# Feed-forward tail: how the last two groups' down-projections are shared between accumulation banks

## The chip, the cores and the metric

The kernel runs on one core of a Trainium2 chip. The metric is the device time of one execution in microseconds (us), lower is better. Engine names in what follows: PE is TensorE (matmuls; its weight loads are listed as PEld), DVE is VectorE, ACT is ScalarE, POOL is GpSimd, and SP is SyncE, which issues the DMAs. Each engine runs its own instructions in the order in which they are written, and the engines wait for each other on semaphores.

## The reference

One encoder block over x of 1024 rows and 1024 columns. A mixer (attention and a gated delta rule) comes first; the change lies in the second half, the feed-forward, of which this is the core:

```python
h = rms_norm(x, g_pre_ffn)
u = causal_depthwise_conv(h @ w_up, ffn_conv_w) + ffn_conv_b      # w_up: 1024 x 5632, conv of width 3 along the rows
gate, val = jnp.split(u, 2, axis=-1)                              # 2816 channels each
y = (jax.nn.gelu(gate, approximate=True) * val) @ w_down          # w_down: 2816 x 1024
return x + rms_norm(y, g_post_ffn)
```

All of it is float32. The kernel gets float32 precision from TensorE by splitting both operands of a product into a high and a low part and adding three products: high by high, high by low, low by high. The last line is the important one for this study: the RMS norm needs a whole row of y, so nothing of a row can be written out before the last channel has been added to it.

## The kernel before

The 2816 channels of the feed-forward are worked off in 11 groups of 256 channels (FG = 11), numbered 0 to 10. For each group PE first makes the up-projections of gate and value (`ups`: four results of 48 matmuls and two banks each), ACT and DVE apply the convolution, the GELU and the product, ACT rounds the product to its high part (`y_hi`, L1924) and DVE subtracts to get the low part (`low_part`, L1985). Then PE multiplies y by that group's 256 rows of w_down (`down`). PE is one group behind itself here: step g does the up-projections of group g and then the down-projection of group g - 1, so that the elementwise work of group g is done while PE runs the down-projection.

The down-projection of one group has 16 results: 8 row tiles t of 128 rows, times 2 halves of 512 columns. Each is one PSUM bank (`sums`, four banks in turn, `ps_dn[:, j % 4]`), filled by 6 matmuls: 2 channel blocks k, 3 products each. DVE then adds the bank to the running sum `acc` in SBUF (`accumulate`, L1973; the trace calls that buffer h_t). The semaphore s_dn counts finished banks and s_acc counts banks that were added; PE may reuse a bank when s_acc says that DVE has added it.

Steps 1 to 9 are a hardware loop. Step 10, `step(FG - 1, True)`, is written out: PE does the up-projections of group 10 and `down(10)`, the down-projection of group 9. After it comes `down(FG)`, the down-projection of group 10, the last. Its y lies in the buffers of the up weights (so the trace names f_w_hi and f_w_lo where y stands), and its first matmul waits for s_ylo, that is for both low parts of the last y, and for the weights.

In step 10 DVE does, behind the convolutions, the 16 accumulations of `down(10)` one after the other, with the products (L1995) after the 4th and 7th of them and the low parts after the 10th and 13th.

Then comes the finish, row tile by row tile, on four engines. For tile t: DVE adds the two banks of `down(FG)`; ACT squares and sums the row (L1947); DVE turns the sum into a mean (L2058); POOL raises it to the power -0.5 (L2074); DVE scales the row (L2008, `finish`); POOL adds the residual (L1817; for the last two tiles DVE does that); SP stores the tile. The code of the two engines that alternate is:

```python
for t in range(T + 1):                       # DVE
    if t < T: accumulate both halves of tile t
    if t >= 1: finish(t - 1)                 # waits for POOL's power of tile t - 1, then L2008
    if t < T: wait for ACT's sum of tile t, then L2058
for t in range(T):                           # POOL
    wait for L2058 of tile t, then L2074
    if 1 <= t < T - 1: residual(pool, t - 1) # L1817
```

So POOL adds the residual of tile t - 1 while DVE is due to scale tile t.

Of the kernel before, what the change touches and what calls it, by code (L numbers as in the profile page):

```python
# [20 lines left out]
P = 128  # L21
# [3 lines left out]
ALU = mybir.AluOpType  # L25
# [6 lines left out]
T = S // P  # L32
KD = D // P
HALF = 512
# [1681 lines left out]
FG = FT // 2  # L1716


def ffn_block(nc, io, kept):
# [4 lines left out]
    with ExitStack() as ctx:  # L1724
# [4 lines left out]
        h_t, raw, s_raw, ps_dn = kept.h_t, kept.stage, kept.s_stage, kept.sums  # L1729
# [5 lines left out]
        conv = sb("f_conv", [P, 4, S])  # L1735
# [10 lines left out]
        last = sb("f_last", [P, 2, 3])  # L1746
# [9 lines left out]
        s_whi, s_wlo = sem("f_whi"), sem("f_wlo")  # L1756
# [12 lines left out]
        GATE, VALUE, DOWN = 0, 1, 2  # L1769
# [9 lines left out]
        def n_down(g):  # L1779
            return 3 * g + 2  # L1780

        LAST_DOWN = n_down(FG) - 2

        def steps(eng, step):
            with eng.Fori(1, FG - 1) as g:
# [6 lines left out]
        def dn_w(part, kind):  # L1792
            return (w_hi, w_lo)[part][:, kind].rearrange("p (k n) -> p k n", k=2)

        def y_of(part, last):
            if last:
                return (w_hi, w_lo)[part][:, VALUE].rearrange("p (c s) -> p c s", c=2)
            return (y_hi, y_lo)[part][:]
# [85 lines left out]
        @block.scalar  # L1884
        def _(act):
            def split(n, kind, slot, loads):
                act.wait_ge(s_raw[slot], 16 * loads)
                act.copy(w_hi[:, kind], raw[:, slot]).then_inc(s_whi, 1)  # L1888

            def first(n, q, ct):  # L1890
                act.wait_ge(s_pair, n + 1)
                act.activation(conv[:, q], ps_up[:, q % 2], ACT.Identity, bias=taps[:, bass.ds(ct + NT, 1)],  # L1892
                               scale=taps[:, bass.ds(ct + (FTAPS - 1) * 2 * FT, 1)]).then_inc(s_first, 1)

            def step(g, last, lead=False):
                if not lead:
                    act.wait_ge(s_dn, g * 16 - 15)
                    split(n_down(g), DOWN, 0, g * 2 + 1)
                    act.wait_ge(s_prod, 2 * g)
                for c in range(2):  # L1900
                    first(4 * g + c, c, g * 2 + c)
                for c in range(2):
                    act.wait_ge(s_conv, 4 * g + c + 3)
                    act.activation(conv[:, c], conv[:, c], ACT.Gelu_apprx_tanh).then_inc(s_gelu, 1)
                if not last:
                    act.wait_ge(s_pair, 4 * g + 2)
                    split(n_gate(g + 1), GATE, 0, 2 * g + 2)
                else:
                    act.wait_ge(s_pair, 4 * g + 2)
                    split(LAST_DOWN, GATE, 0, 2 * FG)  # L1910
                if not lead:
                    act.wait_ge(s_ylo, 2 * g)
                for c in range(2):
                    first(4 * g + 2 + c, 2 + c, g * 2 + (c + FT))
                if not last:
                    act.wait_ge(s_pair, 4 * g + 4)
                    split(n_value(g + 1), VALUE, 1, g + 2)
                for c in range(2):
                    act.wait_ge(s_prod, 2 * g + c + 1)
                    if last:  # L1920
                        act.wait_ge(s_pair, 4 * g + 4)
                    elif not lead:
                        act.wait_ge(s_dn, 16 * g + 1)
                    act.copy(y_of(0, last)[:, c], conv[:, 2 + c]).then_inc(s_yhi, 1)  # L1924

            def h_hi_part(part, k):
                act.copy(h_hi[:, k, OTHERS[part]], h_t[:, k, OTHERS[part]]).then_inc(s_hhi, 1)

            y_flat = ps_dn[:, 0:2].rearrange("p a b -> p (a b)")
            split(1, GATE, 0, 1)  # L1930
            act.activation(last_y, y_flat, ACT.Square, accum_out=last[:, 0, 0:1]).then_inc(s_lsq, 1)
            for k in range(KD):
                h_hi_part(0, k)
            act.wait_ge(s_lx, 1)
            act.activation(last_y, kept.x[:], ACT.Square, accum_out=last[:, 1, 0:1]).then_inc(s_lsq, 1)
            for k in range(KD):
                h_hi_part(1, k)
            for b in range(2):
                act.wait_ge(s_ltr, b + 1)
                act.copy(h_hi[:, 4 * b:4 * b + 4, LAST_COLS], ps_dn[:, 2 + b].rearrange("p (k c) -> p k c", c=P)).then_inc(s_hhi, 1)  # L1940
            split(2, VALUE, 1, 1)
            act.wait_ge(s_taps, 1)
            step(0, False, lead=True)
            steps(act, step)
            for t in range(T):
                act.wait_ge(s_acc, 16 * (FG - 1) + 2 * t + 2 + 4)
                act.activation(junk[:], acc[:, t], ACT.Square, accum_out=stat[:, 0, t:t + 1]).then_inc(s_sq, 1)  # L1947

        @block.vector
        def _(dve):  # L1950
# [19 lines left out]
            def accumulate(m, t, half):  # L1970
                dve.wait_ge(s_dn, m + 2)
                cols = acc[:, t, half * HALF:(half + 1) * HALF]
                dve.tensor_tensor(cols, ps_dn[:, (2 * t + half) % 4], cols, ALU.add).then_inc(s_acc, 1)  # L1973

            def step(g, last, lead=False):
                if not lead:
                    split(n_down(g), DOWN, 0)
                for c in range(2):
                    convolve(4 * g + c, c, g * 2 + c)
                split(LAST_DOWN if last else n_gate(g + 1), GATE, 0)  # L1980
                for c in range(2):
                    convolve(4 * g + 2 + c, 2 + c, g * 2 + (c + FT))
                def low_part(c):
                    dve.wait_ge(s_yhi, 2 * g + c + 1)
                    dve.tensor_tensor(y_of(1, last)[:, c], conv[:, 2 + c], y_of(0, last)[:, c].bitcast(F32), ALU.subtract).then_inc(  # L1985
                        s_ylo, 1)

                for j in range(2 * T):
                    if not lead:
                        accumulate(g * 16 + (j - 16), j // 2, j % 2)  # L1990
                    if j in (3, 6):
                        c = (j - 3) // 3
                        dve.wait_ge(s_gelu, 2 * g + c + 1)
                        dve.wait_ge(s_conv, 4 * g + c + 5)
                        dve.tensor_tensor(conv[:, 2 + c], conv[:, c], conv[:, 2 + c], ALU.mult).then_inc(s_prod, 1)  # L1995
                    if j == 9 and not last:
                        split(n_value(g + 1), VALUE, 1)
                    if j in (9, 12) and last:
                        low_part((j - 9) // 3)
                if not last:  # L2000
                    for c in range(2):
                        low_part(c)

            def finish(t):
                if t == T - 1:
# [44 lines left out]
            for t in range(T + 1):  # L2050
                if t < T:
                    for half in range(2):
                        accumulate(16 * (FG - 1) + 2 * t + half, t, half)
                if t >= 1:
                    finish(t - 1)
                if t < T:
                    dve.wait_ge(s_sq, t + 1)
                    dve.tensor_scalar(stat[:, 1, t:t + 1], stat[:, 0, t:t + 1], 1.0 / D, EPS, ALU.mult, ALU.add).then_inc(s_ms, 1)  # L2058
# [20 lines left out]
        def _(pe):  # L2079
# [13 lines left out]
                if 1 in halves:  # L2093
                    op.then_inc(s_pair, 1)

            def down(g):
                last = isinstance(g, int) and g == FG
                kind = GATE if last else DOWN
                pe.wait_ge(s_wlo, LAST_DOWN if last else n_down(g))
                pe.wait_ge(s_ylo, 2 * g)  # L2100
                for j in range(2 * T):
                    t, half = j // 2, j % 2
                    pe.wait_ge(s_acc, g * 16 + (j - 15))
                    for k in range(2):
                        y = slice(t * P, (t + 1) * P)
                        cols = slice(half * HALF, (half + 1) * HALF)
                        bank = ps_dn[:, j % 4]
                        pe.matmul(bank, y_of(0, last)[:, k, y], dn_w(0, kind)[:, k, cols], start=(k == 0), stop=False)  # L2108
                        pe.matmul(bank, y_of(0, last)[:, k, y], dn_w(1, kind)[:, k, cols], start=False, stop=False)  # L2109
                        op = pe.matmul(bank, y_of(1, last)[:, k, y], dn_w(0, kind)[:, k, cols], start=False, stop=(k == 1))  # L2110
                    op.then_inc(s_dn, 1)

            def ups(g):
                for kind, n in ((GATE, n_gate(g)), (VALUE, n_value(g))):
# [3 lines left out]

            def step(g, last):
                ups(g)  # L2120
                down(g)

            pe.sem_inc(s_dn, 1)
            pe.wait_ge(s_rows, 64)
# [16 lines left out]
            for c in range(2):  # L2141
                up(2 + c, VALUE, c)
            steps(pe, step)
            down(FG)


# [29 lines left out]
```

## Time and profile before

| | |
|---|---|
| device time, median of 3 runs | 1386.73 us (1386.56 to 1388.36) |
| the profiled execution: its device time | 1386.07 us |
| the profiled execution: its span, first to last instruction | 1384.3 us |
| mean granted TensorE clock | 0.963 of 2.4 GHz |
| PE busy | 1275.3 us, 92% of the span |
| DVE, ACT, POOL busy | 51%, 29%, 11% |
| `down(10)` on PE | 1322.85 to 1344.61 us |
| `down(FG)` on PE | 1344.61 to 1368.1 us |

Times inside the execution are in us from the start of the span. A busy share over the whole span says little of the end: there the engines hand one row tile after another to each other, and the chain that ended last tells which of them is waited for.

### The profile page before, as it was taken

What the parts mean: (1) busy time and instruction counts of PE and PEld (TensorE: products, weight loads), DVE (VectorE), ACT (ScalarE), POOL (GpSimd) and SP (SyncE); (2) the same over time, 40 slices, a digit from 0 to 9 for tenths busy, and PEclk for the clock granted to TensorE, in tenths of its full rate; (3) what the DMA queues carried; (4) which work ended last, traced back from release to release, by engine and by line L of the source; (5) the groups of instructions that cost most, each with busy time, mean ns of one, the idle gap of its engine ahead of it and who ended that gap; (6) DMA issues with size and microseconds to landing.
All of it is one profiled execution on the core that took longest, in us unless ns stands there. A gap on an engine that the chain in (4) does not pass through costs nothing.

```text
span 1384.3 us, 17457 instructions
## 1 busy us (share of the span) xinstructions
PE 1275.3 (92%) x6360; PEld 1075.2 (78%) x6360; DVE 708.2 (51%) x1075; ACT 398.9 (29%) x744; POOL 148.4 (11%) x184
## 2 busy tenths in 40 slices
PE   5999999747599999987999999999999999999995
PEld 4888888647488888876888888888888888888883
DVE  5333444335566666745356362636354454545358
ACT  5221222233544444424241212221212122121212
POOL 1221000021232222221200000000000000000005
PEclk9999999957699999998999999999999999999998
DMA  7320322246123333104221111101010101110123
GB/s 248 122 79 39 111 76 76 62 131 224 48 71 89 103 101 101 58 31 141 76 82 41 61 32 58 61 30 61 30 61 30 61 30 61 36 55 30 68 84 122
DMA packets 90250, 106.65 MB, mean 77 GB/s; under 512 B 17343, under 2 KB 75487, under 8 KB 90207
## 3 DMA queue, kind: packets, MB, share of 16 engines
q1 hardware_dynamic: 90207, 106.09, 23.3%
q8 instruction: 25, 0.41, 0.1%
q14 instruction: 18, 0.15, 0.0%
HBM read 82.97 MB, written 23.10 MB: 77 GB/s over the span
## 4 chain that ended last, share of the span: by engine, by line
PE 50%; POOL 1%; DVE 1%; issue 1%; ACT 0%; POOLq 0%
PE f_ps_up L2091 11%; PE f_ps_up L2090 11%; PE f_ps_up L2092 11%; PE sums L2110 5%; PE sums L2108 5%; PE sums L2109 5%; POOL stage L1817 1%; DVE split L2015 1%; POOL f_conv L1817 0%; POOL f_stat L2074 0%; DVE f_w_lo L1956 0%; ACT f_w_hi L1888 0%; POOLq L1724 0%; DVE f_conv L2028 0%; DVE h_t L2008 0%
## 5 line engine op out<-in xcount | busy, mean ns | idle before, releaser
L2090 PE MATMUL f_ps_up<-split,f_w_hi 128*128 128x512 f32 x704 | 274.9, 391 | 2.6 <-DVE split L2015 2.6
L2091 PE MATMUL f_ps_up<-split,f_w_hi 128*128 128x512 f32 x704 | 274.6, 390 | 0.0
L2092 PE MATMUL f_ps_up<-split,f_w_lo 128*128 128x512 f32 x704 | 274.6, 390 | 0.0
L1961 DVE SCALAR_TENSOR_TENSOR f_conv<-f_ps_up,f_taps,f_conv 128x1023 f32<-128x1023 f32 x88 | 112.8, 1282 | 274.4 <-ACT f_conv L1892 268.9
L2090 PEld LDWEIGHTS f_ps_up<-split,f_w_hi 128*128 128x128 f32 x704 | 132.5, 188 | 31.1 <-DVE split L2015 2.0
L2092 PEld LDWEIGHTS f_ps_up<-split,f_w_lo 128*128 128x128 f32 x704 | 132.6, 188 | 27.7
L2091 PEld LDWEIGHTS f_ps_up<-split,f_w_hi 128*128 128x128 f32 x704 | 132.6, 188 | 27.3
L1892 ACT ACTIVATE f_conv<-f_ps_up,f_taps 128x1024 f32<-128x1024 f32 x44 | 53.1, 1208 | 326.1 <-PE f_ps_up L2092 326.1
L1973 DVE TENSOR_TENSOR h_t<-sums,h_t 128x512 f32<-128x512 f32 x176 | 116.3, 686 | 37.3 <-PE sums L2110 37.1
L2108 PE MATMUL sums<-f_w_hi,f_y_hi 128*128 128x512 f32 x320 | 124.5, 389 | 0.0
L2109 PE MATMUL sums<-f_w_lo,f_y_hi 128*128 128x512 f32 x320 | 124.5, 389 | 0.0
L2110 PE MATMUL sums<-f_w_hi,f_y_lo 128*128 128x512 f32 x320 | 124.5, 389 | 0.0
L1956 DVE TENSOR_TENSOR f_w_lo<-stage,f_w_hi 128x2048 fp32r<-128x2048 f32 x33 | 75.6, 2290 | 49.0 <-ACT f_w_hi L1888 49.0
L2074 POOL TENSOR_TENSOR f_stat<-f_stat,f_power 128x1 f32<-128x1 f32 x8 | 5.4, 670 | 694.5 <-DVE f_stat L2058 694.5
L488 PE MATMUL ps_g<-wbuf,tile_hi 128*128 128x512 f32 (+1 forms) x192 | 70.2, 366 | 5.8 <-DVE wbuf L419 5.8
L508 PE MATMUL ps_g<-h_hi,wbuf 128*128 128x512 f32 x192 | 74.8, 390 | 0.0
L509 PE MATMUL ps_g<-h_lo,wbuf 128*128 128x512 f32 x192 | 74.7, 389 | 0.0
L510 PE MATMUL ps_g<-h_hi,wbuf 128*128 128x512 f32 x192 | 74.7, 389 | 0.0
L435 DVE SCALAR_TENSOR_TENSOR xin<-ps_g,taps,xin 128x1023 f32<-128x1023 f32 (+2 forms) x33 | 42.3, 1282 | 55.8 <-ACT xin L343 53.3
L2109 PEld LDWEIGHTS sums<-f_w_lo,f_y_hi 128*128 128x128 f32 x320 | 60.1, 188 | 12.5
L2110 PEld LDWEIGHTS sums<-f_w_hi,f_y_lo 128*128 128x128 f32 x320 | 60.1, 188 | 12.5
L2108 PEld LDWEIGHTS sums<-f_w_hi,f_y_hi 128*128 128x128 f32 x320 | 60.1, 188 | 12.5
(274 smaller groups left out, 2033.1 us busy)
## 6 DMA issues: line engine op xcount, KB each, us to landing
stage<-in_w_up SPq DMA_DIRECT2D x22, 1024.0 KB, 5.1
stage<-in_w_down SPq DMA_DIRECT2D x11, 1024.0 KB, 4.9
raw<-in_w_in SPq DMA_DIRECT2D x6, 1024.0 KB, 5.9
qkv<-xin SPq DMA_DIRECT2D x11, 512.0 KB, 3.2
rows<-row SPq DMA_DIRECT2D x8, 644.0 KB, 3.2
stage<-rows SPq DMA_DIRECT2D x8, 644.0 KB, 5.5
xin<-in_x SPq DMA_DIRECT2D x8, 512.0 KB, 4.5
raw<-in_w_in SPq DMA_DIRECT2D x8, 512.0 KB, 5.6
```

Source lines behind the costliest of these rows:

```text
L508: pe.matmul(bank, w_hi, h_hi[:, k, cols], start=(k == 0), stop=False)
L509: pe.matmul(bank, w_hi, h_lo[:, k, cols], start=False, stop=False)
L510: op = pe.matmul(bank, w_lo, h_hi[:, k, cols], start=False, stop=(k == KD - 1))
L1956: dve.tensor_tensor(w_lo[:, kind], raw[:, slot], w_hi[:, kind].bitcast(F32), ALU.subtract).then_inc(s_wlo, 1)
L1961: op = dve.scalar_tensor_tensor(conv[:, q, k:S], ps_up[:, q % 2, 0:S - k], taps[:, bass.ds(ct + (FTAPS - 1 - k) * 2 * FT, 1)], conv[:, q, ...
L1973: dve.tensor_tensor(cols, ps_dn[:, (2 * t + half) % 4], cols, ALU.add).then_inc(s_acc, 1)
L2090: pe.matmul(bank, hi, h_hi[:, k, cols], start=(k == 0), stop=False)
L2091: pe.matmul(bank, hi, h_lo[:, k, cols], start=False, stop=False)
L2092: op = pe.matmul(bank, lo, h_hi[:, k, cols], start=False, stop=(k == KD - 1))
L2108: pe.matmul(bank, y_of(0, last)[:, k, y], dn_w(0, kind)[:, k, cols], start=(k == 0), stop=False)
L2109: pe.matmul(bank, y_of(0, last)[:, k, y], dn_w(1, kind)[:, k, cols], start=False, stop=False)
L2110: op = pe.matmul(bank, y_of(1, last)[:, k, y], dn_w(0, kind)[:, k, cols], start=False, stop=(k == 1))
```

## The change

The down-projections of groups 9 and 10 are no longer both done as 16 banks of 6 matmuls. For row tiles 0 to 3 (`APART = T // 2` is 4) nothing changes in kind: group 9's bank, an accumulation, later group 10's bank, an accumulation. For row tiles 4 to 7 a single bank takes group 9's 6 matmuls and then group 10's 6, and DVE adds it once. So `down(10)` has 8 banks instead of 16, and what was `down(FG)` is now `down_last`: 8 banks of 6 matmuls, then 8 banks of 12. In step 10 DVE has 8 accumulations, and its products come after the 1st and 2nd of them, the low parts after the 4th and 6th. The counts that ACT and DVE wait for in the finish become `LAST_SUM + ...`, since 8 accumulations fewer are counted.

```diff
+        APART = T // 2
+        LAST_SUM = 16 * (FG - 2) + 2 * APART
...
             for t in range(T):
-                act.wait_ge(s_acc, 16 * (FG - 1) + 2 * t + 2 + 4)
+                act.wait_ge(s_acc, LAST_SUM + 2 * t + 2 + 4)
...
+                if last:
+                    for j in range(2 * APART):
+                        accumulate(g * 16 + (j - 16), j // 2, j % 2)
+                        if j < 2:
+                            product(j)
+                        if j in (3, 5):
+                            low_part((j - 3) // 2)
+                    return
...
-                        accumulate(16 * (FG - 1) + 2 * t + half, t, half)
+                        accumulate(LAST_SUM + 2 * t + half, t, half)
...
+            def down_bank(m, parts, t, half):
+                y, cols = slice(t * P, (t + 1) * P), slice(half * HALF, (half + 1) * HALF)
+                bank = ps_dn[:, (2 * t + half) % 4]
+                pe.wait_ge(s_acc, m + 1)
+                for n, (last, kind, k) in enumerate(parts):
+                    pe.matmul(bank, y_of(0, last)[:, k, y], dn_w(0, kind)[:, k, cols], start=(n == 0), stop=False)
+                    pe.matmul(bank, y_of(0, last)[:, k, y], dn_w(1, kind)[:, k, cols], start=False, stop=False)
+                    op = pe.matmul(bank, y_of(1, last)[:, k, y], dn_w(0, kind)[:, k, cols], start=False, stop=(n == len(parts) - 1))
+                op.then_inc(s_dn, 1)
+
+            def down(g, last):
+                pe.wait_ge(s_wlo, n_down(g))
+                pe.wait_ge(s_ylo, 2 * g)
+                for j in range(2 * (APART if last else T)):
+                    down_bank(g * 16 + (j - 16), before, j // 2, j % 2)
+
+            def down_last():
+                pe.wait_ge(s_wlo, LAST_DOWN)
+                pe.wait_ge(s_ylo, 2 * FG)
                 for j in range(2 * T):
+                    down_bank(LAST_SUM + j, final if j < 2 * APART else before + final, j // 2, j % 2)
```

The order of the instructions on DVE in step 10, first before the change, from the first accumulation of `down(10)` to its last (L1973 accumulations, L1995 products, L1985 low parts; x4 stands for four in a row):

```order
L1973 TENSOR_TENSOR h_t<-sums,h_t 128x512 [waits f_dn] x4
L1995 TENSOR_TENSOR f_conv<-f_conv 128x1024 [waits f_convolved,f_gelu]
L1973 TENSOR_TENSOR h_t<-sums,h_t 128x512 [waits f_dn] x3
L1995 TENSOR_TENSOR f_conv<-f_conv 128x1024 [waits f_convolved,f_gelu]
L1973 TENSOR_TENSOR h_t<-sums,h_t 128x512 [waits f_dn] x3
L1985 TENSOR_TENSOR f_w_lo<-f_conv,f_w_hi 128x1024 [waits f_yhi]
L1973 TENSOR_TENSOR h_t<-sums,h_t 128x512 [waits f_dn] x3
L1985 TENSOR_TENSOR f_w_lo<-f_conv,f_w_hi 128x1024 [waits f_yhi]
L1973 TENSOR_TENSOR h_t<-sums,h_t 128x512 [waits f_dn] x3
```

And in the same place with the change, where the same lines are L1975, L1993 and L1987:

```order
L1975 TENSOR_TENSOR h_t<-sums,h_t 128x512 [waits f_dn]
L1993 TENSOR_TENSOR f_conv<-f_conv 128x1024 [waits f_convolved,f_gelu]
L1975 TENSOR_TENSOR h_t<-sums,h_t 128x512 [waits f_dn]
L1993 TENSOR_TENSOR f_conv<-f_conv 128x1024 [waits f_convolved,f_gelu]
L1975 TENSOR_TENSOR h_t<-sums,h_t 128x512 [waits f_dn] x2
L1987 TENSOR_TENSOR f_w_lo<-f_conv,f_w_hi 128x1024 [waits f_yhi]
L1975 TENSOR_TENSOR h_t<-sums,h_t 128x512 [waits f_dn] x2
L1987 TENSOR_TENSOR f_w_lo<-f_conv,f_w_hi 128x1024 [waits f_yhi]
L1975 TENSOR_TENSOR h_t<-sums,h_t 128x512 [waits f_dn] x2
```

Of the instructions that stand ahead of the second low part, 13 accumulations have become 6.

On PE, the order at a bank of row tiles 4 to 7 of the last pass with the change (L2110, L2111 and L2112 are the three products; with f_y_hi and f_y_lo it is group 9's y, with f_w_hi alone or f_w_lo as the second name group 10's); the first row takes a new bank, and the row after these 12 takes the next:

```order
L2110 MATMUL sums<-f_w_hi,f_y_hi 128x512 [waits f_acc]
L2111 MATMUL sums<-f_w_lo,f_y_hi 128x512
L2112 MATMUL sums<-f_w_hi,f_y_lo 128x512
L2110 MATMUL sums<-f_w_hi,f_y_hi 128x512
L2111 MATMUL sums<-f_w_lo,f_y_hi 128x512
L2112 MATMUL sums<-f_w_hi,f_y_lo 128x512
L2110 MATMUL sums<-f_w_hi 128x512
L2111 MATMUL sums<-f_w_lo,f_w_hi 128x512
L2112 MATMUL sums<-f_w_hi,f_w_lo 128x512
L2110 MATMUL sums<-f_w_hi 128x512
L2111 MATMUL sums<-f_w_lo,f_w_hi 128x512
L2112 MATMUL sums<-f_w_hi,f_w_lo 128x512
```

The first six of them stood in `down(10)` before, ahead of the wait for the last y. PE has the same number of matmuls in all; the wait for s_ylo stands 48 matmuls earlier in its order. The orders of ACT, POOL and SP are the same as before.

## Rows read from the trace of the kernel before

**Rows 1.** Windows at the end: length, busy us (and count) per engine, clock, DMA.
```profile
1322.85:1344.60 21.75, 21.75 (x97) 18.02 (x96) 16.73 (x21) 3.31 (x3) 0.00 (x0) 1.00 0.05 13
1344.60:1368.10 23.50, 22.21 (x97) 17.67 (x95) 20.60 (x23) 6.91 (x12) 12.22 (x9) 1.00 0.37 146
1368.10:1384.30 16.20, 0.33 (x2) 0.00 (x0) 12.68 (x13) 2.30 (x4) 7.25 (x5) 0.60 0.40 162
```

**Rows 2.** Chain that ended last, in order of time: start, length, what.
```profile
1373.62 2.31 POOL f_conv L1817
...
1377.12 1.57 POOLq L1724
...
1380.03 1.23 DVE f_conv L1817
```

**Rows 3.** Timeline of PE, both down-projections: start, length, instruction [idle before].
```profile
1322.85 0.39 PE L2108 MATMUL sums<-f_w_hi,f_y_hi 128*128 128x512 f32 x1
...
1344.61 0.39 PE L2108 MATMUL sums<-f_w_hi 128*128 128x512 f32 x1
...
1347.10 0.39 PE L2110 MATMUL sums<-f_w_hi,f_w_lo 128*128 128x512 f32 x1
...
1361.25 0.50 PE L2108 MATMUL sums<-f_w_hi 128*128 128x512 f32 x1 [0.16 <-DVE h_t L1973]
1361.59 0.40 PE L2109 MATMUL sums<-f_w_lo,f_w_hi 128*128 128x512 f32 x1
...
1365.39 0.50 PE L2108 MATMUL sums<-f_w_hi 128*128 128x512 f32 x1 [1.13 <-DVE h_t L1973]
```

**Rows 4.** Timeline of DVE in step 10 and at the first finished tile.
```profile
1326.81 2.47 DVE L1973 TENSOR_TENSOR h_t<-sums,h_t 128x512 f32<-128x512 f32 x4
1329.20 1.22 DVE L1995 TENSOR_TENSOR f_conv<-f_conv 128x1024 f32<-128x1024 f32 x1
1330.33 0.68 DVE L1973 TENSOR_TENSOR h_t<-sums,h_t 128x512 f32<-128x512 f32 x1
...
1341.34 1.22 DVE L1985 TENSOR_TENSOR f_w_lo<-f_conv,f_w_hi 128x1024 fp32r<-128x1024 f32 x1
...
1347.53 0.69 DVE L1973 TENSOR_TENSOR h_t<-sums,h_t 128x512 f32<-128x512 f32 x1 [0.60 <-PE sums L2110]
1349.44 0.15 DVE L2058 TENSOR_SCALAR f_stat<-f_stat 128x1 f32<-128x1 f32 x1 [1.22 <-ACT x_tile L1947]
```

**Rows 5.** Timeline of DVE in the finish of the row tiles.
```profile
1350.86 1.28 DVE L2008 SCALAR_TENSOR_TENSOR h_t<-h_t,f_stat,g_post 128x1024 f32<-128x1024 f32 x1
...
1360.52 1.27 DVE L1973 TENSOR_TENSOR h_t<-sums,h_t 128x512 f32<-128x512 f32 x2
1361.72 2.96 DVE L2008 SCALAR_TENSOR_TENSOR h_t<-h_t,f_stat,g_post 128x1024 f32<-128x1024 f32 x1
...
1376.94 0.14 DVE L2058 TENSOR_SCALAR f_stat<-f_stat 128x1 f32<-128x1 f32 x1
```

**Rows 6.** Timelines of ACT (two rows) and of POOL (one row).
```profile
1330.45 1.05 ACT L1924 CAST f_w_hi<-f_conv 128x1024 fp32r<-128x1024 f32 x1 [6.19 <-DVE f_conv L1995]
...
1348.25 1.06 ACT L1947 ACTIVATE x_tile<-h_t 128x1024 f32<-128x1024 f32 x1 [12.78 <-DVE h_t L1973]
...
1361.20 2.40 POOL L1817 TENSOR_TENSOR stage<-stage,h_t 128x1024 f32<-128x1024 f32 x1
```

**Rows 7.** PE's timeline around a pause earlier in the program, between mixer projections.
```profile
620.57 1.09 PE L1625 MATMUL sums<-m_table,m_mix_a 128*128 128x128 f32 x4 [2.97 <-DVE m_y L1332]
...
625.00 0.63 PE L1637 MATMUL sums<-split,m_mix_lo 128*128 128x512 f32 x1
625.42 0.63 PE L1635 MATMUL sums<-split,m_mix_hi 128*128 128x512 f32 x1
```

**Rows 8.** Windows there, with columns as in the first group.
```profile
624.00:627.20 3.20, 3.19 (x8) 2.55 (x9) 1.44 (x2) 0.69 (x2) 0.54 (x1) 0.50 0.40 164
627.20:632.00 4.80, 4.80 (x27) 3.99 (x25) 0.00 (x0) 0.12 (x1) 0.00 (x0) 0.99 0.68 194
```

More of the change, by code:

```diff
@@ L1986, in low_part, with product @@
                         s_ylo, 1)
+                def product(c):
+                    dve.wait_ge(s_gelu, 2 * g + c + 1)
+                    dve.wait_ge(s_conv, 4 * g + c + 5)
+                    dve.tensor_tensor(conv[:, 2 + c], conv[:, c], conv[:, 2 + c], ALU.mult).then_inc(s_prod, 1)
+                if last:
[6 more added lines that the diff above has]
+                    return
                 for j in range(2 * T):
@@ L1991, in step @@
                     if j in (3, 6):
[L1992 to L1996, printed above, removed]
-                        split(n_value(g + 1), VALUE, 1)
[L1998 to L2002, printed above, removed]
+                        product((j - 3) // 3)
+                    if j == 9:
+                        split(n_value(g + 1), VALUE, 1)
+                for c in range(2):
+                    low_part(c)
             def finish(t):
@@ L2094, in up @@
                     op.then_inc(s_pair, 1)
[L2096 to L2099, printed above, removed]
-                pe.wait_ge(s_ylo, 2 * g)
-                for j in range(2 * T):
[L2102 to L2111, printed above, removed]
+            def down_bank(m, parts, t, half):
[7 more added lines that the diff above has]
+                op.then_inc(s_dn, 1)
+            before, final = ([(last, kind, k) for k in range(2)] for last, kind in ((False, DOWN), (True, GATE)))
+            def down(g, last):
+                pe.wait_ge(s_wlo, n_down(g))
+                pe.wait_ge(s_ylo, 2 * g)
+                for j in range(2 * (APART if last else T)):
[3 more added lines that the diff above has]
+                pe.wait_ge(s_ylo, 2 * FG)
+                for j in range(2 * T):
+                    down_bank(LAST_SUM + j, final if j < 2 * APART else before + final, j // 2, j % 2)
             def ups(g):
@@ L2120, in step @@
                 ups(g)
-                down(g)
+                down(g, last)
             pe.sem_inc(s_dn, 1)
@@ L2143, in _ @@
             steps(pe, step)
-            down(FG)
+            down_last()
 _INS = ["x", "g_pre_mix", "w_in", "gdn_conv_w", "gdn_A_log", "gdn_dt_bias", "gdn_norm_w", "attn_sinks", "w_out",
```

## The prediction

> **What bounds the kernel now.** Over the whole span PE is the bound, so I first asked the windows at the end where that stops being true [rows 1]. During the down-projection of group 9 PE has no idle time at all: 21.75 of 21.75 us. In the last one it pauses a little (22.21 of 23.50). Behind it lie 16.2 us in which PE does nothing and the kernel still runs. Then I read the chain that ended last [rows 2]: its end holds no matmul, only POOL's residual (L1817, 2.31 us), POOL's power (as POOLq) and DVE's last steps. So the end is set by the finish of the row tiles, and PE waits for it twice, at 1361.25 and at 1365.39, where its next bank had not been added yet [rows 3].
>
> What the finish costs is on DVE and POOL. The scaling L2008 takes 1.28 us for the first tile and 2.96 us for a later one [rows 5]; in the second case POOL's residual runs from 1361.20 to 1363.60 [rows 6] and L2008, which began at 1361.72, ends 1.08 us after it. The two alternate: L2058, power, residual, scaling, L2058. From the first tile's L2058 (1349.44) [rows 4] to the eighth's (1376.94) [rows 5] this takes 27.5 us, 3.9 us a tile. PE makes a tile's 12 matmuls in 2.72 us: 96 matmuls lie between 1322.85 and 1344.61 [rows 3], 0.2267 us each. So in the last pass PE runs ahead of the finish, which starts late (1349.44) because all of group 9 comes first.
>
> **The change, step by step.** PE's matmuls stay 192 in number with the same shapes. What moves is when a row tile is complete, and when PE needs the last y.
>
> *The wait for the last y.* With 8 banks instead of 16, PE reaches that wait at 1322.85 + 48 x 0.2267 = 1333.73. When is the second low part ready? DVE starts its accumulations at 1326.81, behind the convolutions, which do not move. From then on it goes by start-to-start distances: four accumulations take 1329.20 - 1326.81 = 2.39, 0.60 each; a product takes 1330.33 - 1329.20 = 1.13 [rows 4], and a low part, of the same size and duration (1.22), the same. Ahead of the second low part there now stand, in the order: accumulation, product, accumulation, product, two accumulations, low part, two accumulations. That is 6 x 0.60 + 3 x 1.13 = 6.98, so it starts at 1333.79 and ends 1.22 later, at 1335.01. Is one of its own inputs later than that? ACT's cast starts 0.03 after the product's end (1329.20 + 1.22 = 1330.42, cast at 1330.45) and takes 1.05 [rows 6]; the second product ends at 1326.81 + 0.60 + 1.13 + 0.60 + 1.22 = 1330.36, its cast at 1331.44, over 2 us early. The banks are there too: PE starts the fifth at 1328.29 and the sixth at 1329.65 and has them done 1.6 us later, DVE wants them at 1332.59 and 1333.19. So DVE's own queue ends last.
>
> PE starts 0.04 after DVE (as at 1361.25, 0.04 behind the first of the two accumulations that begin at 1360.52), and its first matmul after a pause has the next 0.34 behind it (1361.25 to 1361.59) instead of 0.2267, 0.11 lost [rows 3, 5]. The last pass therefore begins, in effect, at 1335.16: a new stall of **1.43 us**, where the trace of before shows none (1344.61 follows without a gap).
>
> *PE's last pass.* It has 48 + 96 = 144 matmuls. Does PE wait for a bank? Tile t needs the banks of tile t - 2 to be added. Tile 0 is complete at 1335.16 + 11 x 0.2267 + 0.39 = 1338.04 and added by 1338.8; PE wants its banks for tile 2 at 1340.6. Later tiles: in the old order the accumulation of tile 4 began 1360.52 - 1349.44 = 11.1 after the first L2058 [rows 4, 5]. The first L2058 now comes at 1338.08 + 0.69 + 1.22 = 1339.99 (the same 1.22 between accumulation and L2058 as from 1347.53 + 0.69 to 1349.44), so tile 4 is taken up by 1351.1 or as soon as PE has it (1335.16 + 72 x 0.2267 = 1351.5), and PE wants its banks back at 1356.9. No wait. The last matmul starts at 1335.16 + 143 x 0.2267 = 1367.58 and ends 0.39 later, at **1367.97**, nearly where it ended before. PE's end hardly moves; what lies behind it does.
>
> *The finish.* Its eight tiles need 27.5 us from L2058 to L2058, so from 1339.99 it could be at the eighth at 1367.5. PE delivers tiles 4 to 7 only every 24 x 0.2267 = 5.44 us, slower than that, so the finish waits for PE. Is POOL out of DVE's way at the end? Tile 6 is complete at 1335.16 + 119 x 0.2267 + 0.39 = 1362.53 and its L2058 comes 0.04 + 0.69 + 1.22 later, at 1364.5; power and residual ended 3.1 after an L2058 before (1360.5 to 1363.60) [rows 5, 6], so tile 5's residual ends at 1367.6, ahead of the last accumulation. The eighth L2058: last matmul ends 1367.97; the accumulation starts 0.04 later (1347.10 + 0.39 to 1347.53) [rows 3, 4], takes 0.69; L2058 comes 1.22 after its end: 1369.92. The scaling of tile 6 stands ahead of it on DVE, but now takes 1.28 and not 2.96, since POOL has nothing left to do then: 1368.6 to 1369.9, just about equal. Before it was at 1376.94 [rows 5]: **7.0 us earlier**. What follows (power, scaling, residual, the store) has the same order and the same neighbours, DVE's residual of tile 6 beside POOL's power included [rows 2]; I leave it at 1384.3 - 1376.94 = 7.36.
>
> *What costs nothing.* The 8 accumulations that go (0.60 each, 4.8 us of DVE) pay only through the order above, since DVE idles in the last pass. The loads of the residual's tiles 4 to 7 wait for the low parts and move up with them. The loop's instructions keep their order.
>
> *The sum.* Span 1384.3 - 7.0 = 1377.3. The profiled execution took 1386.07, 1.77 more than its span, so 1379.05 for it; the median of the runs is 0.66 above that execution. Against the median: 1386.73 - 7.0 = **1379.7**.
>
> *The clock behind the new stall.* This is the one place that rows price both ways. The pause of 1.13 at 1365.39 lay in a window of full clock, 2.4 GHz, and the matmuls behind it did not slow [rows 1, 3]. Our pause is 1335.05 less the end of the matmul before, 1333.50 + 0.39: 1.16 us, nearest to that one, and behind 11 us without a gap. The pause of 2.97 at 620.57 was followed by 1.2 GHz (0.50) for some 8 matmuls at 0.43 us, then by full clock [rows 7, 8]: 8 x 0.20 = 1.6 us. I take 0 and keep 1.6 for the range. The Trainium skill's page "TensorE: Matmul & The Clock Gate", section "A second HAM failure mode: psum-queue depth-cycling", says that a PE which goes round PSUM banks and idles briefly between groups has its clock fall and rise again and loses throughput to it. By that rule the new hand-over would cost a low stretch, and the sum would be 1381.3. This trace does not agree: four banks in turn with two pauses, and a granted clock of 1.00 throughout.
>
> **The rivals.** (A) The clock falls once at the new stall: 1379.7 + 1.6 = 1381.3. For it, the rows at 620 us; against it, those at 1365 us. (B) There is no stall, because DVE is quicker than its queue suggests: 1.43 less, 1378.3. Against it, DVE's whole queue from 1326.81 on, 8.2 us, would have to shrink by a sixth. (C) The change does not bring what its order suggests: the finish, not PE, sets the end. That needs its seven steps to take more than 1369.92 - 1339.99 = 29.9 us instead of 27.5, 4.3 a tile; for a gain under 0.2% (2.8 us) they would have to take 34.1, 4.9 a tile, and the time would be 1384 or more. For it: L2008 and POOL's residual do hold each other up. Against it: with tiles 5.44 apart they meet less often. (D) Slower: the stall comes when PE is the bound again, and the clock does not come back. Each matmul at 1.2 GHz costs 0.20 more, so from 35 of the 144 on (some 15 us) the kernel is slower than before; all of them would give 1379.7 + 28.6 = 1408. Against it: the low stretch at 620 us ended within 8 matmuls while PE was kept busy [rows 8].
>
> **How the numbers follow.** My forecast 0.80, A 0.08, B 0.04, C 0.05, D 0.03. The likeliest gives 1379.7. The range of 1378.2 to 1382.0 takes in the forecast with half a microsecond for the spread of runs, and A and B; C and most of D lie outside. A change of 0.2% (2.8 us) is about what a measurement of this kernel can tell. The forecast, A and B are all faster by more, 0.92, and some of C too: faster 0.94, the same 0.04, slower 0.02 (D with a low stretch of 15 us or more).
>
> **What would show it.** Right: PE idle for 1.1 to 1.2 us just before 1335.1, released by DVE's low part; no other gap on PE up to about 1368; the first L2058 near 1340.0, the eighth near 1369.9; the last L2008 before it at 1.3 us; a span near 1377.3; the chain that ended last running through PE's matmuls up to 1368. Wrong: matmuls 0.43 us apart behind the stall (A, D); waits of PE for accumulations in tiles 4 to 7, or a residual of POOL still running after 1368 (C). What would upset the whole sum is a first wait for y that is much longer than 1.4 us, because every microsecond of it goes straight to the end.

## The result and the profile after

The changed kernel takes 1382.01 us (median of 9 runs, 1378.71 to 1388.23) against 1390.91 us for the kernel before (median of 9 runs, 1386.56 to 1394.46): a ratio of 0.9939, 95% interval 0.9922 to 0.9956. Timed once more it was 0.9947 (0.9924 to 0.9971). So the change is faster by half a per cent, as forecast (7.0 of 1386.73 is 0.50%). The time itself is 0.01 us above the range and 2.3 us above the forecast of 1379.7: the median of the kernel before, too, is 4.2 us above that of the three runs from which the level was taken.

Since the runs of one kernel differ by up to 12 us and the effect is 7, the profiles are compared here by one stretch: the **tail**, from DVE's first accumulation in step 10 to the end of the span. Before it was 1384.3 - 1326.81 = 57.49 us [rows 4]; now it is 1376.7 - 1326.19 = 50.51. The difference is 6.98 us; the other 0.62 of the two spans' difference comes from work ahead of the tail.

PE's timeline after the change, around the wait for the last y and at the end (start, length, instruction, idle before; L2110 to L2112 are the three products):

```profile
1333.02 0.39 PE L2112 MATMUL sums<-f_w_hi,f_y_lo 128*128 128x512 f32 x1
1334.49 0.47 PE L2110 MATMUL sums<-f_w_hi 128*128 128x512 f32 x1 [1.09 <-issue]
1334.80 0.39 PE L2111 MATMUL sums<-f_w_lo,f_w_hi 128*128 128x512 f32 x1
...
1367.01 0.39 PE L2112 MATMUL sums<-f_w_hi,f_w_lo 128*128 128x512 f32 x1
```

This answers to [rows 3]: the two waits for a bank are gone, and one new pause of 1.09 us stands where the last y is awaited. The view puts it down to "issue"; DVE's timeline shows what it was:

```profile
1326.19 0.68 DVE L1975 TENSOR_TENSOR h_t<-sums,h_t 128x512 f32<-128x512 f32 x1
1326.79 1.21 DVE L1993 TENSOR_TENSOR f_conv<-f_conv 128x1024 f32<-128x1024 f32 x1
...
1333.18 1.21 DVE L1987 TENSOR_TENSOR f_w_lo<-f_conv,f_w_hi 128x1024 fp32r<-128x1024 f32 x1
...
1339.42 0.15 DVE L2067 TENSOR_SCALAR f_stat<-f_stat 128x1 f32<-128x1 f32 x1 [1.22 <-ACT x_tile L1949]
...
1347.55 2.96 DVE L2017 SCALAR_TENSOR_TENSOR h_t<-h_t,f_stat,g_post 128x1024 f32<-128x1024 f32 x1
...
1367.44 0.69 DVE L1975 TENSOR_TENSOR h_t<-sums,h_t 128x512 f32<-128x512 f32 x1 [2.03 <-PE sums L2112]
1368.04 1.28 DVE L2017 SCALAR_TENSOR_TENSOR h_t<-h_t,f_stat,g_post 128x1024 f32<-128x1024 f32 x1
1369.34 0.15 DVE L2067 TENSOR_SCALAR f_stat<-f_stat 128x1 f32<-128x1 f32 x1
```

The second low part ends at 1334.39 (1333.18 + 1.21), 0.10 ahead of PE's restart. The first L2067 comes 13.23 us after the first accumulation (before: 1349.44 - 1326.81 = 22.63), the eighth 43.15 (before: 50.13) [rows 4, 5]. The idle time of 2.03 us in front of the last accumulation, released by PE, is the sign that PE and no longer the finish is waited for at the end. The scaling L2017 (L2008 before) still takes 2.96 us for a middle tile, beside POOL's residual, but 1.28 for the last but one, beside which POOL has nothing to do any more.

Windows of the two passes on PE (length, then busy us and count for PE, PEld, DVE, ACT, POOL, granted clock, DMA share, GB/s):

```profile
1322.23:1333.40 11.17, 11.17 (x49) 8.75 (x47) 9.69 (x12) 3.32 (x3) 0.00 (x0) 1.00 0.00 0
1334.40:1368.00 33.60, 32.91 (x144) 26.95 (x144) 24.61 (x31) 8.05 (x14) 18.02 (x13) 1.00 0.38 143
```

PE is without a gap up to the pause and behind it, at full clock. The end of the chain that ended last (start, length, what), to be held against [rows 2]:

```profile
1364.69 2.36 POOL f_conv L1819
1367.05 2.49 issue
1369.54 1.55 POOLq L1724
1371.12 1.29 DVE h_t L2017
1372.44 1.22 DVE f_conv L1819
```

The chain still goes by POOL. Its "issue" piece between the last residual and the last power, 1.19 us before, is 2.49 here (and the one ahead of it 2.25; the middle ones are 1.19 as before): for the last tiles POOL itself is waiting for a tile that PE has not yet made.

### The profile page after: what moved, and what is told of

Read it like the earlier page. It is cut to its first block, busy times and chain, and to the rows that moved or that the text cites. A ratio compares the mean times of both kernels' runs of the same rounds, so it can differ in the third digit from the quotient of the medians.

```text
span 1376.7 us, 17449 instructions
## 1 busy us (share of the span) xinstructions
PE 1274.7 (93%) x6360; PEld 1075.0 (78%) x6360; DVE 698.4 (51%) x1067; ACT 398.9 (29%) x744; POOL 148.5 (11%) x184
## 4 chain that ended last, share of the span: by engine, by line
PE 50%; POOL 1%; issue 1%; DVE 1%; ACT 0%; POOLq 0%
PE f_ps_up L2099 12%; PE f_ps_up L2100 12%; PE f_ps_up L2101 12%; PE sums L2110 5%; PE sums L2112 5%; PE sums L2111 5%; POOL stage L1819 1%; POOL f_conv L1819 0%; DVE split L2024 0%; POOL f_stat L2083 0%; DVE f_w_lo L1958 0%; ACT f_w_hi L1890 0%; POOLq L1724 0%; DVE f_conv L2037 0%; DVE h_t L2017 0%
## 5 line engine op out<-in xcount | busy, mean ns | idle before, releaser
L1975 DVE TENSOR_TENSOR h_t<-sums,h_t 128x512 f32<-128x512 f32 x168 | 111.0, 685 | 39.8 <-PE sums L2112 39.7
L2110 PE MATMUL sums<-f_w_hi,f_y_hi 128*128 128x512 f32 x320 | 124.6, 389 | 0.0
L2111 PE MATMUL sums<-f_w_lo,f_y_hi 128*128 128x512 f32 x320 | 124.5, 389 | 0.0
L2112 PE MATMUL sums<-f_w_hi,f_y_lo 128*128 128x512 f32 x320 | 124.5, 389 | 0.0
L435 DVE SCALAR_TENSOR_TENSOR xin<-ps_g,taps,xin 128x1023 f32<-128x1023 f32 (+2 forms) x33 | 42.3, 1281 | 55.8 <-ACT xin L343 53.3
L2110 PEld LDWEIGHTS sums<-f_w_hi,f_y_hi 128*128 128x128 f32 x320 | 60.1, 188 | 12.7 <-DVE h_t L1975 0.3
L2112 PEld LDWEIGHTS sums<-f_w_hi,f_y_lo 128*128 128x128 f32 x320 | 60.1, 188 | 12.5
L2111 PEld LDWEIGHTS sums<-f_w_lo,f_y_hi 128*128 128x128 f32 x320 | 60.1, 188 | 12.5
```

## The experiments

A tail can be read from one profile to about 0.1 us, so the theories were set against each other by tails; the ratios are given beside them. The schedule of the prediction, worked out for each variant, is the **theory**: the tail ends a fixed time behind whichever is later, PE's last matmul (with every microsecond of the wait for y in front of it) or the finish's own pace. The main **rival** was that the gain is the accumulations that DVE is spared. The letter F below is the time of the first accumulation in step 10, and the clock is given as a share of 2.4 GHz (0.50 is 1.2 GHz).

| run | banks apart | PE's pause at y | tail expected by the theory | tail | ratio to before, 95% |
|---|---|---|---|---|---|
| before | 16 | none | | 57.49 | |
| the change | 8 | 1.09 | 50.49 | 50.51 | 0.9939 (0.9922 to 0.9956) |
| e1_again | 8 | 1.09 | 50.5 | 50.56 | 0.9947 (0.9924 to 0.9971) |
| e2_apart2 | 4 | 5.47 | 54.7, or 56.3 to 57.1 with the clock down | 56.31 | 0.9990 (0.9973 to 1.0008) |
| e3_apart6 | 12 | none | 52.2 | 52.20 | 0.9961 (0.9941 to 0.9980) |
| e4_order | 16 | none | 57.5 | 57.65 | 0.9996 (0.9979 to 1.0014) |
| e5_low34 | 8 | 0.50 | 49.9 | 49.94 | 0.9943 (0.9921 to 0.9966) |
| e6_low57 | 8 | 2.29 | 51.7, or 53.3 with the clock down | 53.28 | 0.9977 (0.9958 to 0.9997) |
| e7_apart5 | 10 | none | 49.5 | 49.58 | 0.9937 (0.9915 to 0.9958) |
| e8_apart9b | 9 | none | 49.0 | 50.19 | 0.9953 (0.9936 to 0.9970) |
| e9_filled | 8 | filled | 51.7 to 51.9 | 51.73 | 0.9957 (0.9932 to 0.9981) |
| e10_9b_again | 9 | none | 49.2 or 50.2 | 50.14 | one run |
| e11_before | 16 | none | 57.5 | 57.49 | one run |

**e1_again**, the changed kernel without an edit.

> The changed kernel once more, unaltered. I measure its tail, from DVE's first accumulation in step 10 to the end of the span: 57.5 us before the change (1326.81 to 1384.3), 50.5 after it (1326.19 to 1376.7). If the change acts in the tail alone and the spread between runs comes from what stands ahead of it, the tail is 50.5 again within 0.2 whatever the span is, and the ratio lies about 7.0/1388 = 0.5% below 1 (0.994 to 0.996). If the first profile was a lucky one, the tail itself differs by a microsecond or more.

The tail is 50.56, the span 1381.7 instead of 1376.7. The 5 us lie ahead of the tail.

**e2_apart2**, fewer tiles apart:

```diff
-        APART = T // 2
+        APART = 2
...
-                        if j in (3, 5):
-                            low_part((j - 3) // 2)
+                        if j in (2, 3):
+                            low_part(j - 2)
```

> Only row tiles 0 and 1 stand apart (4 banks), tiles 2 to 7 are merged; the low parts follow the 3rd and 4th accumulation. Theory (PE's end plus a fixed rest, and every microsecond of the wait for the last y goes to the end): the second low part ends 7.0 us after the first accumulation, PE has been ready since 1.5 us after it, a stall of 5.7; PE ends 4.2 us later than with the change, tail 54.7, so 2.8 faster than before. If the clock falls in so long a pause, some 8 matmuls at 0.43: 1.6 to 2.4 more, tail 56.3 to 57.1. Rival (the gain is the accumulations that DVE is spared, 0.60 each and now 12 of them, or grows with the share merged): tail 47 to 50.

Twelve accumulations are spared instead of eight, and the gain is nearly gone: the rival falls. The pause is 5.47 us, and behind it the clock is down. PE's row at the restart, and the windows around it:

```profile
1341.11 0.76 PE L2110 MATMUL sums<-f_w_hi 128*128 128x512 f32 x1 [5.47 <-issue]
```

```profile
1340.60:1344.20 3.60, 3.09 (x7) 2.48 (x8) 0.49 (x2) 0.00 (x0) 0.00 (x0) 0.50 0.61 205
1344.20:1349.00 4.80, 4.80 (x22) 3.97 (x21) 2.61 (x5) 1.15 (x2) 0.54 (x1) 0.96 0.73 283
```

The 7 matmuls of the first window run at 0.50 (1.2 GHz), the 22 behind them at nearly full clock. 56.31 is 1.6 more than the 54.7 that the stall alone would give, the price that the prediction took from [rows 8].

**e3_apart6**, more tiles apart (`APART = 6`).

> Row tiles 0 to 5 stand apart, only 6 and 7 are merged (4 accumulations fewer instead of 8). Theory: no stall at the last y (PE gets there 9.6 us after the first accumulation, the low part is ready at 8.2), but the first tile is complete 4.0 us later than with the change, and then the finish's own pace, 27.5 us from the first to the eighth L2067, ends after PE: tail 52.2, so 5.3 faster than before and 1.7 slower than the change. Rival (gain in proportion to the spared accumulations): half of the 7.0, tail 54.0.

52.20: there is no pause at the last y, PE's last matmul starts 0.9 us earlier than with the change (F + 39.91), and the finish, started 4.1 us later (first L2067 at F + 17.32, with F at 1331.90), ends last. Its first and its eighth L2067 are 27.53 us apart, the pace of before:

```profile
1349.22 0.15 DVE L2067 TENSOR_SCALAR f_stat<-f_stat 128x1 f32<-128x1 f32 x1 [1.22 <-ACT x_tile L1949]
...
1376.75 0.14 DVE L2067 TENSOR_SCALAR f_stat<-f_stat 128x1 f32<-128x1 f32 x1
```

Half of the accumulations saved keep three quarters of the gain, so the rival's 54.0 falls here from the other side.

**e4_order**, DVE's new order alone, on the kernel before:

```diff
-                    if j in (3, 6):
-                        c = (j - 3) // 3
+                    if j in ((0, 1) if last else (3, 6)):
+                        c = j if last else (j - 3) // 3
...
-                    if j in (9, 12) and last:
-                        low_part((j - 9) // 3)
+                    if j in (3, 5) and last:
+                        low_part((j - 3) // 2)
```

> The kernel before with one part of the change alone: DVE's order in step 10 (products after the 1st and 2nd accumulation, low parts after the 4th and 6th), nothing merged. Theory: y is ready 7.5 us sooner but PE asks for it only at 1344.6, so nothing moves: tail 57.5, ratio 1.000 within the spread. Rival (the earlier y is what gains): tail shorter by several microseconds.

The low part is ready at F + 8.20 instead of 15.75, and the tail is 57.65: an earlier y that PE does not yet ask for brings nothing.

**e5_low34 and e6_low57**, the change with `if j in (3, 4)` and `if j in (5, 7)` for the low parts.

> The change with the second low part one accumulation earlier (after the 5th instead of the 6th). Theory (each microsecond of the wait for the last y goes straight to the end): low part ready 7.6 after the first accumulation instead of 8.2, PE's pause shorter by 0.6, tail 49.9 against 50.5. Rival (the finish of the tiles sets the end and PE's stall is hidden): tail 50.5, unchanged.

> The change with the low parts after the 6th and 8th accumulation. Theory: low part ready at 9.4, pause 1.2 longer, tail 51.7. Should the clock fall in a pause of 2.3 us, 1.6 more, 53.3. Rival (hidden stall): tail 50.5.

The shorter pause gives its 0.6 straight to the end (49.94). The longer one costs its 1.2 and then 1.6 more, and PE's rows show why:

```profile
1337.82 0.47 PE L2110 MATMUL sums<-f_w_hi 128*128 128x512 f32 x1 [2.29 <-issue]
1338.13 0.40 PE L2111 MATMUL sums<-f_w_lo,f_w_hi 128*128 128x512 f32 x1
...
1338.94 0.63 PE L2111 MATMUL sums<-f_w_lo,f_w_hi 128*128 128x512 f32 x1
1339.37 0.63 PE L2112 MATMUL sums<-f_w_hi,f_w_lo 128*128 128x512 f32 x1
```

The first four matmuls behind the pause follow each other as behind the shorter pause of the change (0.31, then 0.23 and 0.23 apart); from 1338.94 on they are 0.43 apart, until 1341.93.

**e9_filled**, the same with PE kept busy in the pause:

```diff
             def down_last():
+                pe.wait_ge(s_conv, 4 * FG + 2)
+                for _ in range(11):
+                    pe.matmul(ps_up[:, 0, 0:HALF], y_of(0, False)[:, 0, 0:P], dn_w(0, DOWN)[:, 0, 0:HALF], start=True, stop=True)
                 pe.wait_ge(s_wlo, LAST_DOWN)
```

> The kernel with the late low parts (tail 53.3, pause of 2.29 us on PE followed by matmuls at 0.43), with 11 extra matmuls into a free bank of the up-projections in front of the wait for the last y; their result is not used. If the pause is what took the clock down, PE has none to speak of now, the matmuls behind it stay 0.23 apart and the tail is 51.7 to 51.9. Rival (the slow matmuls are of the new pass itself, its operands or banks): still slow, tail 53.3.

51.73. The windows of the same place show no stretch of low clock:

```profile
1336.00:1340.50 4.50, 4.50 (x21) 3.60 (x20) 4.37 (x6) 0.00 (x0) 0.00 (x0) 1.00 0.00 0
1340.50:1344.20 3.70, 3.70 (x17) 3.05 (x17) 1.38 (x2) 0.00 (x0) 0.00 (x0) 1.00 0.71 257
```

So 11 useless matmuls make the tail 1.55 us shorter. The slow stretch of e6 belongs to the pause and not to the matmuls that stand in it.

**e7_apart5 and e8_apart9b**, 10 and 9 banks apart. Where the count is no multiple of 4 the banks of the last pass are shifted, in `down_bank` and in `accumulate`; e8 counts banks instead of tiles:

```diff
-        APART = T // 2
-        LAST_SUM = 16 * (FG - 2) + 2 * APART
+        APART = 9
+        SHIFT = APART % 4
+        LAST_SUM = 16 * (FG - 2) + APART
...
-                bank = ps_dn[:, (2 * t + half) % 4]
+                bank = ps_dn[:, (2 * t + half + shift) % 4]
```

> Row tiles 0 to 4 stand apart (10 banks). Theory: PE reaches the last y 9.6 us after the first accumulation, y is ready at 8.2, no stall; the first tile is complete 1.3 later than with the change and the finish's pace of 27.5 us ends after PE by a little; tail 49.5, 1.0 faster than the change. Rival (what counts is how many banks are merged): 6 instead of 8, so slower than the change, about 52.

> Nine banks stand apart: tiles 0 to 3 and the first half of tile 4, so that PE reaches the last y at 8.3 us, just when it is ready at 8.2. Theory: no stall and the first tile as early as with the change (first L2067 at 13.1); the end is then set by the finish's pace and PE together, tail 49.0, 1.5 faster than the change and the shortest of all splits. Rival (number merged): 7 instead of 8, about 51.

Neither has a pause on PE. Ten banks give 49.58, 0.9 less than the change. With nine, the eighth L2068 came at F + 41.82, within 0.2 of the theory (49.0 less 7.36), but the span ended 8.37 us behind it instead of 7.4, so the tail of 50.19 misses the 49.0. DVE's last row in e8,

```profile
1373.12 1.22 DVE L1820 TENSOR_TENSOR f_conv<-f_conv,h_t 128x1024 f32<-128x1024 f32 x1
```

ends at 1374.34, 4.06 us ahead of the end of the span (1378.4); in the change it is 1376.7 - 1373.66 = 3.04. So I ran it again:

> Nine banks apart once more. In its first profile the eighth L2068 came where the theory put it (41.8 after the first accumulation) but the rest took 8.4 instead of 7.4, the last store ending a microsecond later. If that belongs to the split, 8.4 again and tail 50.2; if it was this one execution's store, 7.4 and tail 49.2.

8.33 again, so it comes with this split. In both profiles two packets of the store's queue, one of 4 KB and one of 4 bytes, come some 0.3 us behind the last store's other packets, and the end comes a microsecond later than otherwise. The DMA views tell what lies in between (queue, packets, MB, share of 16 engines). First e8 from 1375.1 to its end, then e8 from 1376.9, then e7 from 1375.1:

```profile
q1 hardware_dynamic: 144, 0.52, 40.2%
q14 instruction: 1, 0.01, 0.6%
```

```profile
q1 hardware_dynamic: 2, 0.00, 1.7%
```

```profile
q1 hardware_dynamic: 144, 0.52, 51.6%
```

The last store has 144 packets in both kernels, so the two late ones are its own. Between them and the others stands one 8 KB packet of q14, the instruction queue: it starts at 1376.66 and takes 0.31 us, and the store's late 4 KB packet starts as it ends. The second profile shows the same, 0.36 us earlier, as its span ends 0.36 earlier. In none of the other 11 profiles does a q14 packet fall inside the last store. That it holds the store up is read from these times; no run moved it, and it is not shown. Ten banks gave the better tail; the 0.9 us are read from the tail alone, since the interval of the ratio (0.9915 to 0.9958) includes that of the change, 0.9939.

**e11_before**, for the spread between runs.

> The kernel before, unaltered, for a second profile of it. If the spread of its times (1385 to 1397) comes from the mixer, tail 57.5 and feed-forward up to step 10 685.4 to 686.5 us again, and the span differs from 1384.3 by as much as the start of the feed-forward differs from 640.9, with stretches of lower granted clock between 400 and 600 us where it is late. If it comes from the tail or from the feed-forward, those lengths differ.

The tail is 57.49 again. The span is 1392.1, 7.8 longer: the feed-forward starts at 647.78 instead of 640.90, 6.88 later, and up to step 10 it takes 686.83 instead of 685.91, which is 0.3 above the expected 685.4 to 686.5. So most of the difference, and not all of it, lies ahead of the feed-forward. Windows of the same kind of place in the mixer, first in this profile, then in the first one of the same kernel:

```profile
436.00:440.00 4.00, 1.16 (x9) 0.86 (x8) 2.68 (x7) 2.69 (x17) 1.30 (x3) 1.00 0.50 136
440.00:452.00 12.00, 11.86 (x51) 10.76 (x52) 2.93 (x11) 4.41 (x16) 4.34 (x9) 0.57 0.00 1
```

```profile
472.00:476.00 4.00, 1.58 (x13) 1.34 (x13) 2.52 (x9) 3.29 (x19) 1.62 (x4) 1.00 0.48 135
476.00:488.00 12.00, 11.30 (x84) 9.98 (x83) 5.40 (x15) 5.84 (x19) 6.83 (x8) 1.00 0.00 0
```

PE is idle for 2.8 and 2.4 us of the first 4; in the one the 12 us behind it run at 0.57 with 51 matmuls, in the other at 1.00 with 84.

## Why the mechanism was right and the time was not

**The change's worth.** Forecast 7.0 us, measured 6.98 in the tail. *The wait for y*: the low part was to be ready 8.20 us after the first accumulation (1335.01 - 1326.81) and was at 8.20 (1334.39 - 1326.19); the pause was put at 1.16 us and is 1.09. *PE's last pass*: no wait for a bank, last matmul forecast to start at F + 40.77, measured 40.82. *The finish*: first L2067 at F + 13.18 forecast, 13.23 measured; eighth at 43.11, 43.15 measured; the rest 7.36 and 7.36. That the rest came out so exactly is in part luck: it was carried over from before without a look at the instruction queue, and in e8 and e10 it is a microsecond longer. *What costs nothing*: e4 shows that the order alone changes nothing, e2 and e3 that the accumulations spared are not the gain.

**The clock.** I took 0 for the pause of 1.1 us and kept 1.6 for the range. 0 was right for this pause, and e2 and e6 show the 1.6 where the pause is longer, e9 that it goes away with the pause. The Trainium skill, "TensorE: Matmul & The Clock Gate", section "A second HAM failure mode: psum-queue depth-cycling", tells of a bf16 kernel that goes round PSUM banks and whose PE idles briefly and often between groups of matmuls, so that its clock falls and rises again. The prediction read that as a rule for one hand-over, which is wider than the page's case. Here four banks in turn ran 33.60 us at 1.00 behind one pause of 1.09, with no further gap on PE; what frequent short pauses would do, no run here shows.

**What was to be seen.** PE's pause, the two L2067, the 1.28 us scaling and the absence of bank waits came as written. One sign did not: the chain that ended last was to run through PE's matmuls up to 1368 and runs by POOL. That view follows POOL back to its own instruction before and calls the time between "issue"; that it waits for PE is read from DVE's row with 2.03 us before the last accumulation.

**The step that failed** is the last line of the sum, "Against the median: 1386.73 - 7.0 = 1379.7", with "half a microsecond for the spread of runs". The level was mis-sized, not the change. The three runs shown for the kernel before lay between 1386.56 and 1388.36, already 1.8 us; with six more the median was 1390.91, 4.18 above 1386.73. In the later comparisons 32 of its runs went from 1385.71 to 1397.37 (median 1389.85), another 32 from 1385.01 to 1397.10 (1389.44) and 13 from 1385.11 to 1396.01 (1388.52). With a median of 1390.91 the same sum gives 1383.9, with 1389.85 it gives 1382.9; measured were 1382.01 and 1383.63. The two differences of the medians, 8.9 and 6.2, scatter round the 7 of the tail. A time 0.01 us lower would have lain inside the range, and that would have been luck in the level.

In all 13 profiles of this study the feed-forward takes 685.5 to 686.8 us from its first instruction on PE to the first accumulation of step 10, whereas it starts anywhere between 639.84 and 648.17. In the five profiles where it starts by 642.32 (the first ones of before and of the change among them) no stretch of 20 us between 380 and 600 us has a granted clock below 1.00; each of the eight where it starts at 642.61 or later has such a stretch, at 0.74 in the latest two (e2_apart2, e11_before, 440 to 460 us). Over those 77 later runs of the kernel before, the 20 shortest had a mean granted clock of 0.964 and the 20 longest of 0.958.

The rivals are out for the change itself: PE did pause (B), the matmuls behind the pause ran at full clock (A, D), and PE's last matmul and not the finish's own pace set the end (C).

Low clock in the mixer and a late feed-forward go together in these profiles. That the one causes the other is not shown: no run kept PE busy through the mixer's pauses to test it, and why a like pause is followed by a low clock in one execution and not in another stays open.

## What to carry to other kernels

When the last pass over an accumulator must be complete before rows can be finished, the order in which rows become complete decides the end: complete the first rows early at the old cost, merge the contributions of the last rows, and put the split where the producer just does not wait (here 9 or 10 of 16 banks, of which 9 lost a microsecond at its last store; 12 start the finish too late, 4 leave PE waiting 5.5 us). Price a new pause on PE twice, for its length and for the clock behind it. And take the level and the spread from as many runs as the range is meant to hold: the effect was right in the tail to within the 0.1 us to which a tail can be read, and the time was lost on three runs that happened to lie together.

## What the runs showed of the hardware

- Pauses of 0.50 and 1.09 us between two dense stretches on PE left the matmuls behind them at full clock; those of 2.29 and 5.47 us were followed by some 8 matmuls at 1.2 GHz, in the first case only behind the first four. Each such stretch cost about 1.6 us. Pauses between 1.09 and 2.29 us were not tried in this place.
- Eleven matmuls whose result nobody reads, put into a pause of 2.29 us, shortened the tail from 53.28 to 51.73.
- In the two profiles with nine banks apart an 8 KB packet of the instruction queue stands inside the last store for 0.31 us, the store's last 4 KB packet starts behind it, and the span ends 1.0 us further behind the eighth row tile's L2068 than in the others. That the one delays the other is read from the times and was not tested.
- A scaling on DVE with both inputs in SBUF takes 1.28 us alone and 2.96 beside POOL's residual, as before the change. The Trainium skill, "SBUF — State Buffer", section "Who interferes with whom", says that a DVE instruction with two SBUF inputs contends with a GpSimd instruction that reads SBUF, and the rows agree.
